# Which weight slabs of a decoder layer are cast ahead, and when the others are written back as bf16

## The chip, the cores and the metric

One Trainium2 chip, 8 NeuronCores. Each core runs the same program on one sequence of the batch (data parallel, nothing is exchanged between cores). The metric is device microseconds of the slowest core, for one execution of the program.

## The reference

One hybrid decoder layer over x of (8, 2048, 1024) in float32. All weights come in float32.

```python
h = rms_norm(x, g_mix); z = h @ w_in + b_in              # u_a 512, u_b 1024, two gates of 1024
y_a = s5_mixer(u_a)                                      # complex diagonal SSM, GELU, gated by w_glu
y_b = rglru_mixer(u_b)                                   # causal conv of 4, RG-LRU (linear scan in time)
merged = gate_a * (y_a @ w_a_out) + gate_b * (y_b @ w_b_out)
x = x + merged @ w_o
h2 = rms_norm(x, g_ffn)                                  # SwiGLU, hidden size 2816
x = x + (silu(h2 @ w_ffn_gate) * (h2 @ w_ffn_up)) @ w_ffn_down
gate_p = sigmoid(rms_norm(x, g_ple_gate) @ w_ple_gate + b_ple_gate)
x = x + gate_p * rms_norm(p @ w_ple, g_ple)              # embedding gate and embedding
return rms_norm(x, g_final)
```

## The kernel before

**Blocks.** A core works through its 2048 tokens in four blocks of 512 (`TB`, `NB`). In each block the stages follow one another: merge (`mg`, in block 0 `g0`, `h0`, `pa0`, `mg0`), the output projection (`wo`), norm and transposition (`nq`, `ns`, `nt`), SwiGLU in 22 column groups (`ffh` for groups 0 to 2, `ffm` for the others, `ffe` for the product on VectorE), the down projection in two halves of 512 columns (`dnm` for the first three slabs of a half, `dnt` for the last three, tile by tile), the embedding (`pe`, `pq`, `pa`), its gate (`pg`, `px`) and the final norm (`fq`, `pf`). The scans of the next block (S5: `ua`, `bi`, `sx`.., `sy`.., `bo`, `gl`; RG-LRU: `ub`, `lc`, `ri`, `lt`, `lg`, `lq`, `le`) are placed between the matmuls of this block's SwiGLU and down stages. Block 0's own scans run in the opening, ahead of the merge. `ri` makes the two gates of a pair of RG-LRU tiles, and ScalarE evicts them to buffers that become free when the pair before has been scanned and cast (`le`, L1403).

**One order.** `order()` writes out one list of steps by hand. Every engine walks this list and does its own part of each step, so each engine's program, and each DMA queue, is in the order of the list, and waits on semaphores in that order.

**Weight slabs.** The host lays all weights out as 64 entries of 128 x 2048 float32 (`wall`, 1 MB each): 22 SwiGLU entries (`E_FF`, gate and up of one column group), 12 down entries (`E_DN`, six for each half), one for the embedding (`E_PL`), four for its gate (`E_PG`), and others. On the core a slab is 128 x 2048 bf16 (512 KB), held in one of 9 slots. `slab_table` lists 260 uses of slabs in the order of the steps; use n goes to slot n mod 9, and may be loaded when the use n - 9 is done. There are four kinds of transfer:

- a cast: POOL's queue reads float32 from `wall` and writes bf16 into the slot (`issue`, L726, shown as `slot<-wall`);
- a put-back: SP's queue writes the slot to `w_bf` in DRAM (L710, `w_bf<-slot`), four steps or so later; the next load of that slot waits for it (`dcopy`);
- a fetch: SP's queue reads bf16 from `w_bf` into the slot (`fetch`, L638, `slot<-w_bf`), after it has waited for the entry's put-back;
- a cast ahead: POOL's queue casts `wall` to `w_bf`, DRAM to DRAM (L759, `w_bf<-wall`), one entry at each of 11 steps of block 0's opening (`ri` 0 to 7, `k6` 0 and 1, `sym` 0). A fetch of such an entry waits until all of them have landed (`dahead`).

Two constants say which entry goes which way. An entry in `AHEAD` is cast ahead and fetched in every block. An entry in `LATER` is cast in block 0 without a put-back, cast again in block 1 with a put-back, and fetched after that. Any other entry is cast and put back in block 0 and fetched in the later ones. Before, `AHEAD` holds the six down entries of the second half (52 to 57), `E_PL` and the four `E_PG`; `LATER` holds the 11 odd SwiGLU entries. In `build_nc` the choice is

```python
if entry in LATER and key[1] == 0:
    only_cast.append(n)
elif entry >= 0 and entry not in copy_of and entry not in AHEAD:
    copies[n % NSLOT] += 1
    copy_of[entry] = (n % NSLOT, copies[n % NSLOT])
    copied[n] = entry
```

Casts are queued at most four steps after their slot is free and at least one before their use, fetches at the step that frees the slot. SP has more in its queue: in block 0, step `bi` writes the turned S5 input of half a block to `u_rows` in DRAM (L670), waits until that has landed (L672) and reads it back with eight small DMAs (L674); `bo` does the like for the S5 output; `xl` loads x for a later block.

POOL does the roots of the norms (`root`, L731 and L733) and some casts on its engine, in the same order as its DMA issues.

Of the kernel before, what the change touches and what calls it, by code (L numbers as in the profile page):

```python
# [34 lines left out]
E_UA, E_UB, E_GA, E_PA, E_GB, E_PB, E_WO, E_FF, E_DN, E_PL, E_PG, E_GL, NENT = 0, 2, 6, 10, 12, 16, 20, 24, 46, 58, 59, 63, 64  # L35
# [2 lines left out]

HALF_COLS = ((1, 2), (0,))
LAST = (NB - 1, 3)  # L40
LATER = tuple(range(E_FF + 1, E_DN, 2))
AHEAD = tuple(range(E_DN + 6, E_DN + 12)) + (E_PL,) + tuple(range(E_PG, E_PG + 4))


def order():
# [304 lines left out]
def build_nc():  # L350
# [44 lines left out]
    for key, n in slab_of.items():  # L395
        entry = slabs[n][0]
# [4 lines that stand above are left out]
# [22 lines left out]
    with ExitStack() as es:  # L423
# [193 lines left out]
        def slot_free(e, n):  # L617

            end = slab_end[n - NSLOT]
            if isinstance(end, int):  # L620
                e.wait_ge(dn_pe, end)
            else:
                e.wait_ge(*fill_of(end))
            if n - NSLOT in copied:
                e.wait_ge(dcopy[n % NSLOT], 16 * copy_of[copied[n - NSLOT]][1])

        @block.sync
        def sp(e):
            def fetch(n):

                entry, size = slabs[n]
                slot_free(e, n)
                if entry in AHEAD:
                    e.wait_ge(dahead, 16 * len(AHEAD))
                else:
# [83 lines left out]
        def pool(e):  # L719
# [15 lines left out]
            for n, (kind, b, i, j) in enumerate(steps):  # L735
# [21 lines left out]
                elif b == 0 and (kind in ("ri", "k6") or kind == "sym" and i == 0):  # L757
                    entry = AHEAD[i if kind == "ri" else 8 + i if kind == "k6" else 10]
                    e.dma_start(out=wb_d[entry][:, 0:SLOT], in_=wall_d[entry]).then_inc(dahead, 16)  # L759
# [888 lines left out]
```

## Time and profile before

| | |
|---|---|
| time, median of 3 runs | 1185.58 us (1182.28 to 1187.06) |
| time of the profiled execution | 1182.63 us |
| its span on the slowest core (core 1) | 1181.1 us |
| spans of all cores | 1162.3 to 1181.1 us |
| TensorE busy | 1006.2 us (85%) |
| VectorE, ScalarE, POOL busy | 658.7 (56%), 522.8 (44%), 150.8 (13%) us |
| DMA moved | 204.08 MB, 173 GB/s in the mean |
| casts into slots, put-backs, fetches | 64, 53, 192 |

The time is that of the slowest core, and stands 1.5 us above its span in the profiled execution. A busy engine is one that works on an instruction; TensorE's matmuls are pipelined, so 85% is not its peak. Stages have different limits, so the shares are to be read by stretch of time: where an engine stands idle, the view names what released it. PEclk is TensorE's granted clock as a share of 2.4 GHz. The shares of the DMA queues are shares of the time of all 16 DMA engines.

### The profile page before, as it was taken

Reading aid. Unit: us, or ns where it says so; the run is one execution under the profiler, and the core shown is the slowest. Engines: PE = TensorE matmul, PEld = TensorE weight load, DVE = VectorE, ACT = ScalarE, POOL = GpSimd, SP = SyncE. Lnnn points to the kernel's source line nnn. Section 1 sums busy time; section 2 is a strip of 40 time slices with the busy share of each in tenths; the row PEclk is TensorE's granted clock in tenths of the full one; section 3 lists DMA queues with packets and bytes.
Section 4 is the critical chain, followed back from the end, with each engine's and each line's share of the span. In section 5 each row is a group of like instructions: output and inputs, shape, how many; then the busy total and the mean of one; then the engine's idle time right before and its main releaser. Section 6 shows DMA issues by size and latency. Waiting matters only on the chain.

```text
span 1181.1 us, 18358 instructions; the slowest of 8 cores (1162.3 to 1181.1 us)
## 1 busy us (share of the span) xinstructions
PE 1006.2 (85%) x5824; PEld 477.5 (40%) x5824; DVE 658.7 (56%) x984; ACT 522.8 (44%) x750; POOL 150.8 (13%) x278
## 2 busy tenths in 40 slices
PE   2548499878767988999989999999989999999995
PEld 1234244533223433446434444455434444554442
DVE  7799866254646463475863455756744463422135
ACT  3747643265543353236665453246673352321123
POOL 7111322011100120011000110000001110000011
PEclk9968789999878999999999999999999999999998
DMA  9999999989955855948874637746434458454421
GB/s 217 210 179 158 127 181 239 218 178 198 200 90 151 220 174 155 273 117 200 222 195 133 218 130 219 255 130 192 143 98 117 152 193 269 138 172 156 125 99 72
DMA packets 85566, 204.08 MB, mean 173 GB/s; under 512 B 33184, under 2 KB 36320, under 8 KB 85472
## 3 DMA queue, kind: packets, MB, share of 16 engines
q1 hardware_dynamic: 73152, 161.57, 43.7%
q0 software_dynamic: 11888, 40.74, 23.6%
q8 instruction: 50, 0.82, 0.3%
q10 hardware_dynamic: 432, 0.59, 0.2%
q14 instruction: 44, 0.36, 0.1%
HBM read 204.54 MB, written 44.83 MB: 211 GB/s over the span
## 4 chain that ended last, share of the span: by engine, by line
PE 52%; DVE 15%; issue 12%; DMA 9%; ACT 8%; SPq 2%; POOL 1%; DVEq 1%; ACTq 0%; POOLq 0%
PE ps L815 28%; PE ps L990 6%; DMA w_bf<-slot 4%; PE ps L1020 4%; PE ps L963 3%; PE ps L1000 3%; PE ps L975 3%; DVE lcx L1377 3%; DMA u_rows<-w 2%; PE ps L822 1%; DMA slot<-wall 1%; PE ps L1010 1%; ACT L1034 1%; DVE hm L1391 1%; DMA slot<-w_bf 1%
## 5 line engine op out<-in xcount | busy, mean ns | idle before, releaser
L815 PE MATMUL ps<-h,slot 128*128 128x512 bf16 x1216 | 277.0, 386 | 15.7 <-DMA slot<-wall 7.1
L815 PE MATMUL ps<-hm,slot 128*128 128x512 bf16 x896 | 218.6, 394 | 27.3 <-DVE stmp L1422 8.9
L815 PEld LDWEIGHTS ps<-h,slot 128*128 128x128 bf16 x1216 | 119.2, 99 | 166.1 <-issue 32.3
L1513 DVE TENSOR_TENSOR hid<-ftmp,ps 128x512 bf16<-128x512 f32 x88 | 59.3, 684 | 176.6 <-ACT ftmp L1034 116.9
L815 PEld LDWEIGHTS ps<-hm,slot 128*128 128x128 bf16 x896 | 87.9, 101 | 141.7 <-issue 49.4
L990 PE MATMUL ps<-slot,hid 128*128 128x512 bf16 x384 | 89.9, 391 | 7.6 <-DVE hid L1513 6.9
L1034 ACT ACTIVATE hid<-ps,hcol 128x512 f32<-128x512 f32 x58 | 39.4, 685 | 104.0 <-PE ps L815 104.0
L1034 ACT ACTIVATE ftmp<-ps 128x512 f32<-128x512 f32 x88 | 51.1, 597 | 70.2 <-PE ps L815 54.9
L1377 DVE SCALAR_TENSOR_TENSOR lcx<-a2r,colp_sb,lcx 128x512 f32<-128x512 bf16 (+1 forms) x96 | 74.2, 773 | 10.7 <-DVE lcx L1377 0.5
L726 POOL DMA_DIRECT2D slot<-wall x64 | 35.9, 564 | 320.1 <-PE ps L815 238.1
L1000 PE MATMUL ps<-slot,hid 128*128 128x512 bf16 x320 | 72.3, 379 | 0.0
L731 POOL TENSOR_SCALAR rcol<-stat 128x1 f32<-128x1 f32 x80 | 20.9, 262 | 397.7 <-ACT hid L1163 136.0
L1490 DVE SCALAR_TENSOR_TENSOR hid<-hid,ps 128x512 f32<-128x512 f32 x48 | 32.1, 683 | 58.3 <-PE ps L815 55.6
L1034 ACT ACTIVATE hm<-ps,hcol 128x512 f32<-128x512 f32 x48 | 31.7, 685 | 70.4 <-PE ps L842 40.2
L1020 PE MATMUL ps<-slot,h 128*128 128x512 bf16 x256 | 60.7, 380 | 0.4 <-DVE ftmp L1540 0.4
L990 PEld LDWEIGHTS ps<-slot,hid 128*128 128x128 bf16 x384 | 37.7, 100 | 56.7 <-issue 15.6
L815 PE MATMUL ps<-A,slot 128*128 128x512 bf16 x256 | 59.3, 379 | 0.0
L963 PE MATMUL ps<-slot,hid 128*128 128x512 bf16 x256 | 57.4, 379 | 1.1 <-DVE hid L1484 0.6
L1163 ACT ACTIVATE hid<-x_res 128x1024 bf16<-128x1024 f32 x32 | 33.7, 1054 | 48.0 <-DVE x_res L1497 24.5
L815 PE MATMUL ps<-w,slot 128*128 128x512 bf16 x192 | 47.8, 384 | 7.2 <-DVE ftmp L1523 3.8
L1034 ACT ACT_TABLE_LOAD x32 | 41.1, 1283 | 26.3 <-PE ps L975 15.7
L1034 ACT ACTIVATE a2r<-ps,colp_sb 128x512 bf16<-128x512 f32 x32 | 21.9, 684 | 66.0 <-PE ps L815 66.0
(203 smaller groups left out, 1371.8 us busy)
## 6 DMA issues: line engine op xcount, KB each, us to landing
slot<-w_bf SPq DMA_DIRECT2D x185, 512.0 KB, 5.2
slot<-wall POOLq DMA_DIRECT2D x63, 512.0 KB, 14.9
w_bf<-slot SPq DMA_DIRECT2D x52, 512.0 KB, 9.6
x_res<-x SPq DMA_DIRECT2D x16, 512.0 KB, 10.1
out<-x_res SPq DMA_DIRECT2D x15, 512.0 KB, 3.8
w_bf<-wall POOLq DMA_DIRECT2D x11, 512.0 KB, 22.4
stmp<-x SPq DMA_DIRECT2D x10, 512.0 KB, 7.6
gB<-gains SPq DMA_DIRECT2D x8, 512.0 KB, 7.1
```

What stands on the lines that cost most here:

```text
L726: e.dma_start(out=slots[n % NSLOT][:, 0:size], in_=src[:, 0:size]).then_inc(dcast[n % NSLOT], 16)
L815: mm = e.matmul(bank, lhsT=w[:, c0 + k * step:c0 + k * step + 128], rhs=rhs(k), start=(k == 0), stop=(k == kt - 1))
L963: mm = e.matmul(bank[:, hf * 512:(hf + 1) * 512], lhsT=blk(hid, k)[:, i * 128:(i + 1) * 128], rhs=w[:, (k % 4) * 512:(k % 4 + 1) * 512], s ...
L975: mm = e.matmul(bank[:, i * 256:(i + 1) * 256], lhsT=w[:, q * 1024 + k * 128:q * 1024 + (k + 1) * 128], rhs=blk(h2, k)[:, i * 256:(i + 1) ...
L990: mm = e.matmul(bank, lhsT=blk(hid, k)[:, tt * 128:(tt + 1) * 128], rhs=w[:, (k % 4) * 512:(k % 4 + 1) * 512], start=(k == 0), stop=False)
L1000: mm = e.matmul(bank, lhsT=blk(hid, k)[:, j * 128:(j + 1) * 128], rhs=w[:, (k % 4) * 512:(k % 4 + 1) * 512], start=False, stop=(k == 21))
L1020: e.matmul(half, lhsT=blk(h2, k)[:, i * 128:(i + 1) * 128], rhs=w[:, (k % 4) * 512:(k % 4 + 1) * 512], start=(k == 0), stop=False)
L1034: e.activation(out=out, in_=in_, func=func, **kw).then_inc(drained_by(group), 1)
L1163: e.activation(out=gate_tmp(0).bitcast(BF16), in_=xr_tile(j), func=AF.Square, accum_out=stat[:, w:w + 1]).then_inc(nq_a, 1)
L1377: e.scalar_tensor_tensor(out=acc if k < 3 else xcb[i % 2], in0=ub[:, k:k + TB], scalar=col(C_CONVW + 8 * k + i), in1=acc, op0=ALU.mult, op ...
L1490: e.scalar_tensor_tensor(out=t, in0=t, scalar=1.0, in1=bank_of((name, b, i)), op0=ALU.add, op1=ALU.mult).then_inc(drained_by((name, b, i)), 1)
L1513: e.tensor_tensor(out=blk(hid, i), in0=F(i % 2), in1=bank_of(("fu", b, i)), op=ALU.mult).then_inc(drained_by(("fu", b, i)), 1)
```

## The change

It exchanges entries between the two lists. `AHEAD` becomes the 11 odd SwiGLU entries: they are cast DRAM to DRAM in the opening, at the same 11 steps as the old ones, and fetched by SP in every block. `LATER` becomes the 11 even SwiGLU entries and the six down entries of the second half: they are cast in block 0 without a put-back, and cast and put back in block 1. `E_PL` and the four `E_PG` are in no list any more, so they are cast and put back in block 0. Order, slots, steps and arithmetic stay.

```diff
-LATER = tuple(range(E_FF + 1, E_DN, 2))
-AHEAD = tuple(range(E_DN + 6, E_DN + 12)) + (E_PL,) + tuple(range(E_PG, E_PG + 4))
+LATER = tuple(range(E_FF, E_DN, 2)) + tuple(range(E_DN + 6, E_DN + 12))
+AHEAD = tuple(range(E_FF + 1, E_DN, 2))
```

By block, the transfers of the entries that it touches (a cast reads 1 MB, the others 512 KB):

| | before | after |
|---|---|---|
| block 0, SwiGLU | 22 casts, 11 put-backs | 11 casts, 11 fetches |
| block 0, second half of down, embedding and gate | 11 fetches | 11 casts, 5 put-backs |
| block 1, SwiGLU | 11 casts, 11 put-backs, 11 fetches | the same, of the other entries |
| block 1, second half of down | 6 fetches | 6 casts, 6 put-backs |
| blocks 2 and 3 | fetches | fetches |

## Rows read from the trace of the kernel before

**Rows 1.** Spans and mean granted clock of the cores.
```profile
core 1: 1181.1 us, clock 0.945
core 2: 1162.3 us, clock 0.952
core 3: 1172.4 us, clock 0.951
```

**Rows 2.** TensorE's waits on core 1: engine, line, releaser: us, times, longest.
```profile
PE ps L815 <- DMA slot<-w_bf: 7.3, 2, 4.4
PE ps L815 <- DMA slot<-wall: 7.1, 1, 7.1
```

**Rows 3.** The same view, core 3.
```profile
PE ps L815 <- DMA slot<-wall: 5.1, 1, 5.1
```

**Rows 4.** Chain that ended last, 195 to 270 us: start, length, what.
```profile
220.28 19.45 DMA u_rows<-w
...
244.68 5.33 DMA w_bf<-slot
...
250.54 14.79 DMA slot<-wall
```

**Rows 5.** TensorE in order of time, core 1, 200 to 275 us: start, length.
```profile
202.51 0.61 PE L822 MATMUL ps<-ident_bf,xnf 128*128 128x128 bf16 x8 [0.55 <-DVE xnf L1509]
...
251.38 7.07 PE L815 MATMUL ps<-h,slot 128*128 128x512 bf16 x32
265.58 5.89 PE L815 MATMUL ps<-h,slot 128*128 128x512 bf16 x16 [7.12 <-DMA slot<-wall]
```

**Rows 6.** Stretch after the wait, core 1: busy us by engine, PEclk, DMA share, GB/s.
```profile
265.60:269.00 3.40, 3.40 (x9) 1.17 (x10) 2.75 (x7) 0.00 (x0) 0.00 (x0) 0.50 1.10 201
```

**Rows 7.** TensorE in order of time, core 2, 198 to 270 us.
```profile
202.04 0.61 PE L822 MATMUL ps<-ident_bf,xnf 128*128 128x128 bf16 x8
...
244.72 7.07 PE L815 MATMUL ps<-h,slot 128*128 128x512 bf16 x32
```

**Rows 8.** ScalarE in order of time, core 1, 262 to 280 us.
```profile
273.88 1.41 ACT L1034 ACTIVATE hm<-ps,hcol 128x512 f32<-128x512 f32 x2
```

**Rows 9.** ScalarE in order of time, core 2, 250 to 264 us.
```profile
261.38 1.27 ACT L1034 ACTIVATE hm<-ps,hcol 128x512 f32<-128x512 f32 x2 [0.23 <-DVE A L1403]
```

**Rows 10.** SP's DMA issues in order of time, core 1, 165 to 290 us.
```profile
248.03 0.37 SPq L670 DMA_DIRECT2D u_rows<-w  x1
272.63 5.95 SPq L674 DMA_DIRECT2D w<-u_rows  x8
```

**Rows 11.** DMA queues, 193 to 240 us: packets, MB, share of 16 engines.
```profile
q0 software_dynamic: 1008, 3.67, 51.2%
```

**Rows 12.** The same view, 284 to 320 us.
```profile
q0 software_dynamic: 1295, 4.74, 81.2%
q1 hardware_dynamic: 788, 2.89, 22.2%
```

**Rows 13.** Page, DMA issues of the whole run: count, KB, median us to landing.
```profile
slot<-w_bf SPq DMA_DIRECT2D x185, 512.0 KB, 5.2
```

**Rows 14.** SP's DMA issues in order of time, core 1, 384 to 412 us.
```profile
400.76 4.82 SPq L638 DMA_DIRECT2D slot<-w_bf  x6
```

**Rows 15.** TensorE in order of time, core 1, 404 to 430 us.
```profile
410.65 2.32 PE L1000 MATMUL ps<-slot,hid 128*128 128x512 bf16 x10
...
424.17 1.90 PE L1020 MATMUL ps<-slot,h 128*128 128x512 bf16 x8
```

**Rows 16.** DMA queues, 500 to 525 us.
```profile
q0 software_dynamic: 288, 1.05, 24.3%
```

**Rows 17.** The same view, 400 to 430 us.
```profile
q1 hardware_dynamic: 2172, 7.39, 83.7%
```

**Rows 18.** TensorE in order of time, core 1, 635 to 730 us.
```profile
661.19 2.32 PE L1000 MATMUL ps<-slot,hid 128*128 128x512 bf16 x10
...
678.57 2.32 PE L1000 MATMUL ps<-slot,hid 128*128 128x512 bf16 x10
```

## The prediction

> **What bounds the kernel now.** I read the spans of the cores first: the time is that of the slowest core, core 1 with 1181.1 us, while core 2 needs 1162.3 and core 3 1172.4 [rows 1]. All run the same program, so the 19 us between cores 1 and 2 are waits that one core has and the other has not. TensorE's waits name them. On core 1 its dense matmuls wait 14.4 us in all for slabs: 7.1 for a cast, 7.3 for two fetches [rows 2]; on core 3 the longest such wait is 5.1 [rows 3]. The chain of waits shows how the 7.1 arises. SP waits 19.45 us for the write of `u_rows` to land, only then issues the put-back of slab `ff 0`, this takes 5.33, only then may POOL cast `ff 8` into the same slot, and that takes 14.79 [rows 4]. The matmuls of `ffm 8` start at 265.58 after 7.12 us of nothing, and run slowly: 16 took 5.89 us, where 32 had taken 7.07 just before [rows 5]. The granted clock was 0.50 in the stretch after the wait, the lower of its two levels, 1.2 GHz [rows 6]. So a stall costs its length and some 2.3 us more (5.89 less half of 7.07). This is what the change can reach: DMA that is late in block 0's SwiGLU stage, some 60 us out of 1181.
>
> **Part 1, taken out of that stage: a gain.** The change turns 11 casts of block 0 (odd slabs) into fetches of bf16, and drops 11 put-backs there (even slabs). The put-back of `ff 0` is one, so the wait of 7.1 loses its cause. How much follows? Core 2 is the measure, since it hardly stalls here. From the transposition at 202 us to the start of `ffm 6` it took 244.72 - 202.04 = 42.7 us, core 1 took 251.38 - 202.51 = 48.9: 6.2 to gain [rows 5, 7]. From there to the eviction of the third gate pair (`ri 2`) core 1 took 273.88 - 251.38 = 22.5, core 2 261.38 - 244.72 = 16.7: 5.8 to gain [rows 5, 7 to 9]. More is not to be had: on core 2 that eviction was released by VectorE's cast at L1403, the end of the RG-LRU of the pair before, and not by TensorE [rows 9]. From here to the end of the stage, LRU pairs follow one another, so a gain up to `ri 2` stays, and a larger one is cut off. Ceiling: 12.0.
>
> What it gives back: odd slabs now stand in SP's queue, in order, behind the waits of step `bi`. The second `u_rows` write was issued at 248.03 and its wait ended at 272.63; eight small DMAs took 5.95 more [rows 10]. The fetch of `ff 9` stands right behind them. Fewer transfers run then. A cast keeps all 16 DMA engines busy for 3.44 us (51.2% of 47 us for 3.67 MB, which are 7 casts [rows 11]), a put-back or fetch for 1.45 (22.2% of 36 us for 2.89 MB, 5.5 transfers [rows 12]). Without three casts and two put-backs the wait of 24.6 should shrink by 13.2 to 11.4; it starts some 5 earlier, at 243 (by then two casts and two put-backs fewer, 9.8, against three fetches more, 4.4). So `ff 9` is asked for at 243 + 11.4 + 6 = 260.4 and lands 5.2 later, as the median fetch does [rows 13], at 265.6. TensorE wants it right behind `ri 2`, 12 earlier than before: 273.88 - 12 = 262. The 3.6 between come off: **-8.4**. Bounds: -12 with no wait, and +4.8 if the `u_rows` wait stays 24.6 (243 + 24.6 + 6 + 5.2 = 278.8, 16.8 after 262).
>
> **Part 2, brought into block 0's down and embedding-gate stages: a loss.** Six down slabs (52 to 57) and four `pg` slabs were fetches; now they are casts, `pl` too. `pl` and the first three down slabs have time: their slots come free one after the other while nothing else is cast. The others all wait for the same stretch. Down slabs 55 to 57 need slots whose put-backs land from 400.76 on, the moment when the first of the old fetches went out [rows 14], and the four `pg` casts queue behind them on POOL. Seven casts at 3.23 each (81.2% of 36 us for 4.74 MB, 9.04 casts [rows 12]) are 22.6 us of all engines. Two loads of x and two `ua` fetches of SP share them, 4 x 1.45 = 5.8, and half of the next three fetches, 2.2; 1.5 for the start. The last `pg` slab lands at 400.76 + 22.6 + 5.8 + 2.2 + 1.5 = 432.9. TensorE wants it in the middle of the second half of `pg 0`, at 424.17 + 0.86 = 425.0 [rows 15]: it is late by 7.9. The down slabs are late by two or so before that (`dnt` starts at 410.65 [rows 15]), which is contained in the 7.9. With the slow clock after it, 2.3: **+10.2**. Bounds: at 3.04 a cast (24.3% of 25 us for two [rows 16]) and only the four others, 427.9, so +2.9 without a clock loss; at 3.44 [rows 11] and 1.78 a transfer (83.7% of 30 us for 14.1 [rows 17]), all seven in full, 438.9: +13.9, with the clock +16.2.
>
> The Trainium skill (DMA: Bandwidth & Descriptors, Anatomy of one DMA, the SWDGE path) gives a fit of about 2.0 us fixed plus the bytes at 436 GB/s. Taken for the 1.05 MB that a cast reads, seven in a row would be an estimated 2.0 + 7 x 2.4 = 18.8 us in place of 22.6, and the last slab 4 earlier. This trace has 3.04 to 3.44 a cast, so the sum goes by the rows.
>
> POOL's own issue costs nothing that shows, the roots of the norms that now stand behind blocked casts are some 5 us late at worst, behind the same stall. The five put-backs of `pl` and `pg` are issued while TensorE works on `pg 1` to `pg 3`, and their slots are refilled only after `pg 3`. If that cover is gone, block 1's first fetches are late by them, 5 x 1.45 = 7.
>
> **Part 3, block 1: small.** Odd and even change places in the SwiGLU stage: 11 casts, 11 put-backs and 11 fetches as before, so nothing. Six down slabs are cast and put back in place of fetched. Three of them get their slots when `dnt 3` of the first half ends, 661.19 + 2.16 = 663.4, and the third is wanted two slabs' use into `dnt 0` of the second half, 678.57 + 1.7 = 680.3 [rows 18]. Three casts, 9.7, some four other transfers, 5.8, and 0.8 land it at 679.7. I take **+1**; with 3.44, six others at 1.78 and 0.8 it would be 685, so 0 to 5.
>
> The opening keeps its 11 DRAM to DRAM casts at the same steps, only of other slabs. They are wanted earlier, from step `mg0 1` on in place of the down stage, but the last is issued at `sym 0`, some 50 steps ahead, and SP's fetch before that one waits for a put-back anyway: 0. If that cover is gone, the first SwiGLU slab is late, and block 0 with it. Blocks 2 and 3 don't change.
>
> **Sum.** -8.4 + 10.2 + 1 = +2.8 on the profiled execution, whose span is 1181.1 and whose time is 1182.6. The median of the runs shown is 1185.6, 3 above it, so **1188**. The other cores hold the maximum up: core 3 can gain at most about its 5.1, say 3, pays the same 11.2, and comes to 1172.4 + 8.2 = 1180.6, close to core 1's 1183.9. That is why a larger gain on core 1 alone would not help much.
>
> **Rivals.**
> 1. *The late casts are nearly hidden.* At 3.04 a cast and little beside them, part 2 is 2.9, and part 1 gives 12. Core 1: 1181.1 - 12 + 2.9 = 1172; core 3: 1172.4 - 5.1 + 2.9 = 1170. Against before -9, so 1177, faster. For it: the cores are some 12 us apart by then (`ri 2` at 273.88 and 261.38 [rows 8, 9]), so fewer of them cast at once. Against: no stretch has casts under 3.0. It decides where the last `pg` slab lands before 429. The fit of the Trainium skill above (same page and section) points this way, with an estimated landing at 429.
> 2. *The casts come in slower.* At the upper bound part 2 is +16.2: 1188 + 6 = 1194. For it: loads and fetches of block 1's start fall into the same stretch, and it is denser than any now.
> 3. *SP's queue takes the place of the put-back.* If the second `u_rows` wait doesn't shrink, `ff 9` is late by 16.8 and part 1 is a loss of 4.8: 4.8 + 11.2 = +16, 1201. Against: its length is that of what stands before it, and much of that goes.
>
> **Chances.** Forecast 0.54, rival 1 0.17, rival 2 0.21, rival 3 0.08. No measurement of this kernel tells less than about 0.5% (6 us) from no change; the forecast lies within that, rivals 2 and 3 beyond it above, rival 1 below: faster 0.17, same 0.54, slower 0.29. The likeliest case by itself spans 1181 to 1193; the range for 8 in 10 reaches to rival 1 and past rival 2, 1177 to 1198.
>
> **What would show it.** Part 1: no wait for a slab of over 3 us before 300 us on any core, `ri 2` evicted some 10 earlier on core 1 and `ff 9` landing within 5 of its use. Part 2: seven casts between 390 and 435 that land 3 to 4 us apart, and a wait of TensorE for one in `pg 0` of 5 to 8 us, followed by slow matmuls. Part 3: no more than 3 us at `dnt 0` of block 1. The prediction is wrong if that wait in `pg 0` is missing (rival 1), if it is over 10 (rival 2), or if odd fetches are waited for in the SwiGLU stage (rival 3).

## The result, and the profile after

In the first comparison the changed kernel took 1200.84 us (median of four runs), the kernel before 1186.32 in the same series: a ratio of 1.0117, 95% interval 1.0076 to 1.0157. A second series (run 2 below) gave 1.0100 (1.0064 to 1.0137). So the change costs about 12 to 14 us. Ratios leave out executions in which the cores of a die ran at a lower clock and the time was longer. The forecast was 1188, the upper end of its range 1198: slower than the range holds.

The spans and mean granted clocks of the cores in the profiled execution after, whose time is 1196.93 us [rows 1 are those of before]:

```profile
core 1: 1184.2 us, clock 0.947
core 2: 1182.1 us, clock 0.945
core 3: 1168.2 us, clock 0.952
core 4: 1195.4 us, clock 0.924
...
core 7: 1187.6 us, clock 0.944
```

Core 4 ends last, and its clock is the lowest. But that is not what makes the change slow: the profile of run 2 has no core below 0.942 and still takes 1199.44 us. I read core 1, as before, and keep core 4's clock for the end.

**The SwiGLU stage of block 0**, TensorE on core 1 in order of time [rows 5]:

```profile
206.68 0.61 PE L822 MATMUL ps<-ident_bf,xnf 128*128 128x128 bf16 x8 [3.26 <-DVE xnf L1509]
...
249.34 10.52 PE L815 MATMUL ps<-h,slot 128*128 128x512 bf16 x48
...
268.48 6.09 PE L815 MATMUL ps<-h,slot 128*128 128x512 bf16 x16 [5.58 <-DMA slot<-w_bf]
```

The wait of 7.12 us for a cast is gone: where 32 matmuls ran and the engine then stood still, 48 run without a break. Two waits stand around the gain. The transposition waits 3.26 us for the norm (0.55 before), and `ffm 9` waits 5.58 for its fetch and then runs slowly, 16 matmuls in 6.09 (32 took 7.07 in the kernel before). The eviction of the third pair of gates on ScalarE, which was at 273.88 [rows 8], and SP's issues [rows 10]:

```profile
265.99 1.27 ACT L1034 ACTIVATE hm<-ps,hcol 128x512 f32<-128x512 f32 x2 [3.61 <-DVE A L1403]
```

```profile
243.16 1.47 SPq L670 DMA_DIRECT2D u_rows<-w  x1
253.00 4.76 SPq L674 DMA_DIRECT2D w<-u_rows  x8
257.91 3.58 SPq L638 DMA_DIRECT2D slot<-w_bf  x5
```

**Down and embedding gate of block 0**: the same core's waits for transfers from 380 to 445 us, and the DMA queues from 400 to 432 us (packets, MB, share of 16 engines). Before, no slab was waited for between 398 and 440 us.

```profile
PE ps L1020 <- DMA slot<-wall: 5.7, 3, 3.1
PE ps L1000 <- DMA slot<-wall: 1.5, 1, 1.5
PE ps L815 <- DMA w<-z_rows: 0.9, 1, 0.9
```

```profile
q0 software_dynamic: 992, 3.34, 63.5%
q1 hardware_dynamic: 1052, 3.86, 35.6%
```

3.34 MB are 6.4 casts of 0.52 MB, in 63.5% of 32 us: 3.19 us of all 16 engines each. The two queues together fill the engines.

**Block 1's down stage.** The waits on core 1 from 640 to 700 us, first before, then after:

```profile
PE ps L815 <- DVE ftmp L1523: 2.1, 1, 2.1
PE ps L822 <- DVE xnf L1509: 1.2, 1, 1.2
```

```profile
PE ps L815 <- DVE ftmp L1523: 3.4, 1, 3.4
PE ps L822 <- DVE xnf L1509: 3.1, 1, 3.1
```

No slab is waited for. But two waits for VectorE are longer, 3.2 us in sum. This looks small beside the rest; the runs show that it is the part that was forecast worst.

### The profile page after: what moved, and what is told of

Same layout as the page of the kernel before. It is cut to its first block, busy times and chain, and to the rows that moved or that the text cites. A ratio compares the mean times of both kernels' runs of the same rounds, so it can differ in the third digit from the quotient of the medians.

```text
span 1195.4 us, 18259 instructions; the slowest of 8 cores (1168.2 to 1195.4 us)
## 1 busy us (share of the span) xinstructions
PE 1022.2 (86%) x5731; PEld 485.2 (41%) x5824; DVE 655.8 (55%) x984; ACT 523.5 (44%) x750; POOL 152.0 (13%) x284
## 3 DMA queue, kind: packets, MB, share of 16 engines
q1 hardware_dynamic: 72288, 158.69, 41.9%
## 4 chain that ended last, share of the span: by engine, by line
PE 57%; DVE 12%; issue 12%; ACT 8%; DMA 7%; SPq 1%; POOL 1%; DVEq 1%; ACTq 0%; POOLq 0%
PE ps L815 32%; PE ps L963 5%; PE ps L990 4%; PE ps L1020 4%; PE ps L975 4%; DVE lcx L1377 2%; PE ps L1000 2%; DMA slot<-wall 2%; PE ps L822 2%; DMA x_res<-x 2%; DMA stmp<-x 2%; ACT L1034 1%; PE ps L920 1%; ACT hm L1034 1%; PE ps L915 1%
## 5 line engine op out<-in xcount | busy, mean ns | idle before, releaser
L815 PE MATMUL ps<-h,slot 128*128 128x512 bf16 x1185 | 271.3, 385 | 11.6 <-ACT ftmp L1034 6.7
L815 PE MATMUL ps<-hm,slot 128*128 128x512 bf16 x875 | 225.6, 409 | 23.1 <-DVE stmp L1422 8.8
L815 PEld LDWEIGHTS ps<-hm,slot 128*128 128x128 bf16 x896 | 90.4, 103 | 143.1 <-issue 70.5
L990 PE MATMUL ps<-slot,hid 128*128 128x512 bf16 x375 | 88.4, 390 | 7.5 <-DVE hid L1513 6.2
L726 POOL DMA_DIRECT2D slot<-wall x70 | 39.8, 570 | 365.2 <-PE ps L815 243.9
L1000 PE MATMUL ps<-slot,hid 128*128 128x512 bf16 x315 | 74.4, 387 | 1.9 <-DMA slot<-wall 1.6
L1020 PE MATMUL ps<-slot,h 128*128 128x512 bf16 x249 | 62.7, 393 | 6.4 <-DMA slot<-wall 5.7
L1034 ACT ACTIVATE hm<-ps,hcol 128x512 f32<-128x512 f32 x48 | 31.7, 686 | 71.1 <-PE ps L842 37.8
L815 PE MATMUL ps<-A,slot 128*128 128x512 bf16 x251 | 62.0, 393 | 0.4
L1490 DVE SCALAR_TENSOR_TENSOR hid<-hid,ps 128x512 f32<-128x512 f32 x48 | 32.1, 683 | 52.5 <-PE ps L815 49.8
L963 PE MATMUL ps<-slot,hid 128*128 128x512 bf16 x249 | 59.3, 393 | 1.0 <-DVE hid L1492 0.4
L815 PE MATMUL ps<-w,slot 128*128 128x512 bf16 x187 | 48.3, 393 | 11.6 <-DVE ftmp L1523 5.5
L1509 DVE SCALAR_TENSOR_TENSOR xnf<-x_res,rcol,gB 128x1024 bf16<-128x1024 f32 x32 | 41.0, 1280 | 13.9 <-POOL rcol L733 13.9
## 6 DMA issues: line engine op xcount, KB each, us to landing
w_bf<-slot SPq DMA_DIRECT2D x51, 512.0 KB, 11.6
```

What stands on the lines that cost most here:

```text
L726: e.dma_start(out=slots[n % NSLOT][:, 0:size], in_=src[:, 0:size]).then_inc(dcast[n % NSLOT], 16)
L815: mm = e.matmul(bank, lhsT=w[:, c0 + k * step:c0 + k * step + 128], rhs=rhs(k), start=(k == 0), stop=(k == kt - 1))
L963: mm = e.matmul(bank[:, hf * 512:(hf + 1) * 512], lhsT=blk(hid, k)[:, i * 128:(i + 1) * 128], rhs=w[:, (k % 4) * 512:(k % 4 + 1) * 512], s ...
L990: mm = e.matmul(bank, lhsT=blk(hid, k)[:, tt * 128:(tt + 1) * 128], rhs=w[:, (k % 4) * 512:(k % 4 + 1) * 512], start=(k == 0), stop=False)
L1000: mm = e.matmul(bank, lhsT=blk(hid, k)[:, j * 128:(j + 1) * 128], rhs=w[:, (k % 4) * 512:(k % 4 + 1) * 512], start=False, stop=(k == 21))
L1020: e.matmul(half, lhsT=blk(h2, k)[:, i * 128:(i + 1) * 128], rhs=w[:, (k % 4) * 512:(k % 4 + 1) * 512], start=(k == 0), stop=False)
```

## The experiments

Two measures recur. *Ratio* is the time over that of the kernel before in the same series, with its 95% interval; 1% is 11.9 us. *Mean core* is the span, averaged over the eight cores and over the runs that the comparison uses, less the same of the kernel before: it tells what an average core pays, while the ratio goes by the slowest. In each trace I also took the time between the starts of two of TensorE's matmuls, averaged over the six cores whose records are complete: the 1900th to the 2200th (block 0, from the down stage into the gate stage) and the 3200th to the 3400th (block 1, second half of the down stage).

| run | ratio (interval) | mean core, us | 1900 to 2200, us | 3200 to 3400, us |
|---|---|---|---|---|
| 1 before, again | 0.9992 (0.9973 to 1.0011) | +0.2 | 62.7 | 44.1 |
| 2 changed, again | 1.0100 (1.0064 to 1.0137) | +10.3 | 72.3 | 45.4 |
| 3 part 1 alone | 0.9922 (0.9895 to 0.9948) | -6.4 | 62.8 | 42.2 |
| 4 parts 2 and 3 alone | 1.0148 (1.0121 to 1.0176) | +14.6 | 74.1 | 46.4 |
| 5 down slabs of part 2, and 3 | 1.0121 (1.0091 to 1.0150) | +10.1 | 68.7 | 48.2 |
| 6 pl and pg of part 2 | 1.0110 (1.0087 to 1.0133) | +10.0 | 71.1 | 43.7 |
| 7 as run 4, half casts | 1.0070 (1.0040 to 1.0099) | +6.3 | 62.2 | 46.9 |
| 8 part 3 alone | 1.0085 (1.0052 to 1.0117) | +6.8 | 62.7 | 49.6 |
| 9 as run 8, square later | 1.0057 (1.0030 to 1.0084) | +3.8 | 62.7 | 45.0 |
| 10 before, square later | 0.9973 (0.9955 to 0.9991) | -2.1 | 62.7 | 41.8 |
| 11 changed, square later | 1.0079 (1.0049 to 1.0110) | +9.0 | 71.7 | 43.7 |
| 12 changed, no part 3 | 1.0044 (1.0019 to 1.0069) | +6.1 | 71.4 | 41.9 |
| 13 changed, root first | 1.0155 (1.0124 to 1.0186) | +15.5 | 71.9 | 46.4 |

The profiles of the kernel before and of the changed kernel have 62.4 and 70.1 in the fourth column, 42.6 and 45.8 in the fifth. Differences between runs of different series carry an uncertainty of some 4 to 5 us. The diffs below are shortened: sets of entries stand in words, and helper lines are left out.

**Runs 1 and 2: is it the clock?** Both kernels unchanged.

> The kernel before, unchanged, for the granted clock of each core in several executions. In the profile of the changed kernel cores 4 and 5 had a mean granted clock of 0.924 and 0.929, and 0.81 from 165 to 265 us, where the other six had 1.00. Theory A (the change fills TensorE in block 0's SwiGLU stage, and the lower clock follows from that): no core below 0.94 in any execution here, 1182 to 1187 us. Theory B (the chip grants the lower clock to some cores in some executions, whatever the change does): pairs of cores at 0.92 to 0.93 here as well, as often as with the change, and the spans of those cores 8 to 15 us above the rest.

> The changed kernel, unchanged, on the same chip as the kernel before. Both theories: about 1197 to 1205 us if some cores have 0.92 to 0.93. Theory A: such cores in nearly every execution, none with the kernel before. Theory B: as many as with the kernel before; and where all cores are above 0.94, about 1188 us, the largest span of an undisturbed core in the profile of after (core 7, 1187.6).

Neither theory held whole. Theory A asks for such cores in nearly every execution with the change. In the first comparison all five executions of the changed kernel had two to six cores at 0.92 to 0.93, but of the six here only one had a pair at 0.92 (1206.76 us). Theory B asks for them with the kernel before as well: there is none in this series, and one execution in the series of runs 11 and 12. So whether the change brings the lower clock stays open. But the other five executions here, with all cores above 0.935, took 1194.68 to 1200.32, still 1% up, where theory B had 1188. The clock does not explain the loss.

**Runs 3 and 4: each side alone.**

```diff
 # run 3, on the changed kernel
-LATER = even SwiGLU + down 52..57
+LATER = even SwiGLU
+STAND = {down 52..57, pl, pg: the eleven odd SwiGLU entries}   # fetched in their place
 # run 4, on the kernel before
-LATER = odd SwiGLU
-AHEAD = down 52..57, pl, pg
+LATER = odd SwiGLU + down 52..57
+AHEAD = ()     # the opening's eleven casts go to a spare tensor
```

> Part 1 without part 2: odd SwiGLU slabs cast DRAM to DRAM in the opening, even ones without put-backs in block 0; the six down slabs, pl and pg are fetched as before, but the data fetched is that of odd SwiGLU slabs, since their own casts are left out (so the numbers of the down and embedding stages are not those of the reference; sizes, waits and transfers are). The prediction's step: 8.4 us below before on the slowest core, so 1177. From the rows of after, without its waits for casts in pg 0 and in the down stage (4 to 7 us, and some 2 of slow clock): core 7 at 1187.6 - 9 = 1179. Theory A: cores 4 and 5 keep the clock of 0.81 in the SwiGLU stage, 1195.4 - 7 = 1188. Theory B: 1177 to 1180 where no core has the lower clock.

> Parts 2 and 3 without part 1: SwiGLU as before; the six down slabs, pl and pg are cast in block 0 and the DRAM to DRAM casts of the opening go to a spare tensor that nothing reads. The prediction's step: 10.2 + 1 above before, so 1194. From the waits that the profile of after shows for these casts (4.2 to 7.2 us, and 2.3 of slow clock): 6.5 to 9.5 above, 1189 to 1192. Theory A: no core at a lower clock in the SwiGLU stage. Theory B: as often as in the kernel before.

Part 1 alone gains 9.3 us (6.2 to 12.5), where the step said 8.4. Parts 2 and 3 alone lose 17.6 (14.4 to 20.9), where the steps said 11.2: most of the error is there. No core of either profile had a low clock.

**Runs 5 and 6: part 2 in two halves**, on the kernel before.

```diff
 # run 5
+LATER = odd SwiGLU + down 52..57;  AHEAD = pl, pg
 # run 6
+LATER = odd SwiGLU;                AHEAD = down 52..57
 # both: opening casts of the entries left out go to the spare tensor
```

> Of part 2 the six down slabs alone (with part 3), on the kernel before: pl and pg stay cast in the opening and fetched, the six down slabs are cast in block 0 and their casts of the opening go to a spare tensor that nothing reads. Theory A, as the prediction has it (seven casts in one row, of which the last pg slab is waited for): three late casts alone are 2 to 3 late at dnt, and with part 3 the sum is 3 to 6 above before, 1192 to 1195. Theory B (the down slabs and block 1 are what costs): 10 to 17 above, 1199 to 1206.

> Of part 2 pl and the four pg slabs alone, on the kernel before: the down slabs stay cast in the opening and fetched. Theory A: without the three down casts ahead of them the last pg slab lands 3 x 4.2 = 12.6 earlier (in the changed kernel the casts here land 4.1 to 4.4 us apart), about when it is wanted: 0 to 4 above before, 1188 to 1193. If the two halves of part 2 add up (17.7 in all on the slowest core) and the first half is 3 to 6, this one is 12 to 15, 1200 to 1203.

Run 5 (the down slabs, and part 3) costs 14.4 us, run 6 (`pl` and `pg`) 13.1, and together they cost 17.6: they neither add up nor hide behind each other as theory A had it. The trace of run 6 shows what it missed. Only `pl` and `pg` are cast, yet what is waited for are the fetches of the down slabs, on core 3 from 380 to 445 us:

```profile
PE ps L1002 <- DMA slot<-w_bf: 7.7, 2, 5.2
```

These fetches go out together with the four casts. Issues and median us to landing there, 400 to 430 us; over the whole run before, a fetch took 5.2 [rows 13]:

```profile
slot<-wall POOLq DMA_DIRECT2D x4, 512.0 KB, 15.0
slot<-w_bf SPq DMA_DIRECT2D x4, 512.0 KB, 15.7
stmp<-x SPq DMA_DIRECT2D x2, 512.0 KB, 18.5
```

All three kinds took 15 to 18.5 us, so what was wanted first paid for all that was in flight. Run 5's fifth column (48.2, against 43.7 of run 6, which has no part 3) points to block 1 as well. With part 3 at the 10.1 of run 8, some 4 of run 5's 14.4 are left for its down slabs.

**Run 7: volume or order?** On run 4:

```diff
+if entry in SPARE and n < slab_of[("dn", 1, 0, 0)]:   # block 0's casts of part 2
+    size //= 2
```

> Part 2 and 3 alone, as in that run, but the block 0 casts of the six down slabs, of pl and of the four pg slabs move only half of their columns (the other half of the slot keeps old data, so the numbers of these stages are not the reference's). Queue order, slots, waits and put-backs stay. Theory V (the stage waits for the volume that the DMA engines have to move between 400 and 437 us: seven casts landed 4.1 to 4.4 us apart): the casts land some 2 us apart, the waits in the down and pg stages of block 0 fall from 11.6 in all to 0 to 3, and the time to 1191 to 1195, with part 3's 3 left. Theory O (order: the slots come free late, since the put-backs land at 402 to 404 and the queues are in order): 1200 or more.

On core 0, from 380 to 445 us, no slab is waited for any more:

```profile
PE ps L826 <- DVE xnf L1513: 1.9, 2, 1.3
PE ps L819 <- ACT hm L1038: 1.7, 1, 1.7
PE ps L1024 <- DVE ftmp L1544: 0.6, 1, 0.6
```

The stretch falls from 74.1 to 62.2, as without part 2. So theory V holds: volume it is; queues, slots and put-backs were the same. Run 4 less run 7 is 9.3 us for part 2. But 8.3 us are left where I had expected 3.

**Run 8: part 3 alone**, on the kernel before.

```diff
+BLOCK1 = down 52..57   # the opening casts them to a spare tensor, block 0 fetches them from there,
+                       # block 1 casts and puts them back; block 0's transfers stay as they were
```

> Part 3 alone, on the kernel before: block 0 fetches the six down slabs from a spare tensor that the opening's casts fill, so nothing of block 0 changes; in block 1 they are cast and put back in place of fetched. The prediction's step: +1 (0 to 5), 1188 to 1190. From the profiles: the stretch of block 1's second down half took 45.4 to 48.3 us in the four runs that have part 3, and 42.2 to 44.1 in those that have not, so +3 on the mean core, and 1190 to 1192.

10.1 us (6.2 to 13.9) in place of 1, about the 8.3 that run 7 had left. On core 2 the four engines tell the chain, ScalarE, GpSimd, VectorE and TensorE in order of time (start, length, idle time before and its releaser):

```profile
659.12 1.06 ACT L1093 ACTIVATE lcx<-stmp 128x1024 bf16<-128x1024 f32 x1 [11.23 <-DMA stmp<-x]
...
660.18 1.00 ACT L1186 ACTIVATE ftmp<-ps 128x1024 bf16<-128x1024 f32 x1
```

```profile
660.44 0.19 POOL L735 TENSOR_SCALAR rcol<-stat 128x1 f32<-128x1 f32 x1 [10.38 <-ACT lcx L1093]
...
661.43 0.19 POOL L735 TENSOR_SCALAR rcol<-stat 128x1 f32<-128x1 f32 x1
```

```profile
662.43 1.28 DVE L1527 SCALAR_TENSOR_TENSOR ftmp<-ps,rcol,gC 128x1024 f32<-128x1024 f32 x1 [10.64 <-POOL rcol L737]
```

```profile
663.86 3.17 PE L819 MATMUL ps<-w,slot 128*128 128x512 bf16 x8 [9.85 <-DVE ftmp L1527]
```

Read it upwards. TensorE's `glm` needs the bank that VectorE's `pa 1, 1` empties; `pa` needs a root on GpSimd; that root stands behind the root of an x tile of block 3 (`xq 3, 0`), and on ScalarE the embedding's square (L1186) stands behind the square of that tile (L1093), which waits for SP's load of x. That load takes 9.8 us here, next to the new casts, and 5.6 on core 1 before. It is also issued later: SP first waits for its `z_rows` writes to land, so the load goes out 3.5 us after the start of the embedding's matmuls (649.14 and 645.65), and on core 1 before at the same time (648.97 and 648.98). The two make up ScalarE's longer wait (11.2 here, 3.5 there). Issues and median us to landing from 640 to 680 us, first run 8's core 2, then core 1 before:

```profile
slot<-wall POOLq DMA_DIRECT2D x5, 512.0 KB, 9.8
stmp<-x SPq DMA_DIRECT2D x4, 512.0 KB, 10.8
...
z_rows<-w SPq DMA_DIRECT2D x7, 32.0 KB, 5.7
```

```profile
stmp<-x SPq DMA_DIRECT2D x4, 512.0 KB, 6.0
z_rows<-w SPq DMA_DIRECT2D x8, 32.0 KB, 2.5
```

An x load takes 10.8 us in place of 6.0, a write of `z_rows` 5.7 in place of 2.5. The Trainium skill (DMA: Bandwidth & Descriptors, Issuing engines are not separate DMA queues) says that DMAs started by different engines end up on the same 16 DMA engines and interleave there. The rows fit that: SP's loads take 4.8 us more beside GpSimd's casts.

**Runs 9 and 10: take the chain away**, with part 3 and without.

```diff
-("D4", (("xq", 0),)), ("D5", (("xq", 1), ("xs", 0), ("xl", 2)))
+("D5", (("xq", 0), ("xq", 1), ("xs", 0), ("xl", 2)))    # xq 3, 0 behind pe, pq, pa 1, 1
```

> Part 3 alone with one step moved: the square of the first x tile of block 3 (xq 3, 0) stands behind the embedding steps pe, pq, pa 1, 1 of block 1, not ahead of them, on ScalarE, GpSimd and VectorE. In the profile of part 3 alone ScalarE waited 11.2 us for that x load (it shares the DMA engines with three down casts and took 9.8 us, 6.0 in the kernel before), the embedding's square stood behind it, and TensorE's glm waited 9.8 us for ftmp on that core, 2.1 to 5.5 on the others. Theory X (that chain is what part 3 costs): the wait for ftmp falls below 2 us on all cores, and the time by 3 to 7 us, from 1198.6 to 1192 to 1196. Theory R (the casts cost where the second norm's roots stand behind them, or the late x tile is only waited for at its next user, VectorE's scaling): within 2 us of part 3 alone, 1197 to 1200.

> The kernel before with the same step moved, as control. The wait for ftmp is 1.6 to 3.7 us there. Theory X: 0 to 2 us below the kernel before. Theory R: no change.

Core 3 of run 9, 640 to 700 us:

```profile
PE ps L826 <- DVE xnf L1513: 3.1, 1, 3.1
PE ps L819 <- DVE ftmp L1527: 1.7, 1, 1.7
```

The wait for `ftmp` is 1.7 to 1.9 us on all cores (2.1 to 9.8 in run 8), and the stretch of block 1 falls by 4.6 us, where the same move takes 0.8 to 2.3 off the kernel before. In it 3.2 are left over run 10. They stand in the second wait, for `xnf` (3.1 here, 1.2 before), the norm ahead of the gate, and in slow matmuls behind it. The trace shows a chain of the same kind there, from a later x tile. On core 2 of run 9 (ScalarE, then TensorE):

```profile
672.92 1.06 ACT L1093 ACTIVATE lcx<-stmp 128x1024 bf16<-128x1024 f32 x1 [5.49 <-DMA stmp<-x]
```

```profile
682.03 0.61 PE L826 MATMUL ps<-ident_bf,xnf 128*128 128x128 bf16 x8 [3.97 <-DVE xnf L1513]
```

The square of that tile again stands ahead of an embedding square, and through its root, the residual and the norm's square the delay reaches `xnf`. On all eight cores of runs 8 and 9 ScalarE waits 2.8 to 5.9 us for this load and TensorE 1.4 to 4.0 for `xnf`; in run 10 the load is waited for 1.4 at most and `xnf` 1.25 on every core. No run moved this second square.

So in the stretch the traces show theory X, at two tiles in place of one. The times don't: run 9 is 3.3 us below run 8, but the control, run 10, is 3.2 (1.1 to 5.3) below the kernel before, where the chain stood too, at 1.6 to 3.7. The gain with part 3 is not larger than without, within some 5 us, so how much of the 10.1 goes by the first chain is not settled. Run 10 may beat both kernels; 0.27% is less than the bound of 0.5%, but its interval ends below 1.

**Runs 11 and 12: the same in the changed kernel.** Run 11 has the edit of run 9. Run 12 leaves out part 3:

```diff
+STAND = {down 52..57: six of the odd SwiGLU entries}   # from block 1 on fetched in their place
```

> The changed kernel with the square of the first x tile of block 3 behind the embedding steps of block 1, as in the two runs before. If part 3's chain through ScalarE's order works in the changed kernel as it does alone: 2 to 4 us below the changed kernel, so 0.7 to 0.9% above before, 1195 to 1197. If not: 1.0 to 1.2% above, 1198 to 1201.

> The changed kernel without part 3: parts 1 and 2 as they are; from block 1 on the six down slabs are fetched (the data is that of odd SwiGLU slabs, since their own bf16 copies are left out, so the down stages of blocks 1 to 3 are not the reference's). If the prediction's steps for parts 1 and 2 hold, -8.4 + 10.2 = +1.8, and only part 3 was mis-sized: 1188 to 1191, 0.0 to 0.4% above before. If parts 1 and 2 cost more together: over 0.7%, 1195 or more.

Run 12 is 5.2 us above before (2.3 to 8.2). Against 11.9 and 13.9 for the changed kernel, part 3 costs 6.7 to 8.7 there, each within some 5 us. Its fifth column is 41.9, no worse than before. Run 11 gains 2.5 to 4.5, as forecast, but no more than the move gains without part 3 (3.2). Parts 1 and 2 cost 5.2 together, more than their forecast of 1.8, which lies just outside the interval.

**Run 13: the norm ahead of the feed-forward.** On the changed kernel, the cast of slab 0 behind the second root:

```diff
+if n == slab_of[("ff", 0, 0)]:
+    begun[n] = steps.index(("nq", 0, 0, 1))
```

> The changed kernel with one cast moved on GpSimd: that of SwiGLU slab 0, which waits for the put-back of the third pb slab, is issued behind the second root of the norm ahead of the feed-forward (nq 0, 1) and not ahead of the first. In the changed kernel the transpositions of that norm wait 2.9 to 6.4 us near 203 us on seven or eight of the cores, in the kernel before 0 to 4.8 and on half of them. Theory A (the wait is the roots' place behind that cast, and it is what takes back most of part 1's gain in block 0): the wait is under 1 us, and the time 4 to 6 us below the changed kernel, 1193 to 1195. Theory B (the stage is held by something else, or the gain is lost at the next slab): within 2 us of the changed kernel, 1197 to 1200, with longer waits for the first SwiGLU slabs.

The wait for the norm is gone, and the time is 4.5 to 6.5 us worse, not better. Core 3, 196 to 290 us, first run 2, then run 13:

```profile
PE ps L822 <- DVE xnf L1509: 6.4, 1, 6.4
...
PE ps L815 <- DMA slot<-w_bf: 0.8, 1, 0.8
```

```profile
PE ps L817 <- DMA slot<-w_bf: 12.2, 2, 6.8
```

The stall moved to the fetches and grew, more than either theory had it. So a TensorE that is 6 us earlier waits for SP's queue; why it then waits longer than it gained, no run shows.

**Four attempts at a better version.** Run 14 adds to run 13 that SwiGLU slabs 9 and 11, the fetches behind `bi`, are cast in block 0. Run 15 keeps part 1 and casts the eleven entries of part 2 DRAM to DRAM near 300 and 330 us. Run 16 takes run 14's two moves and casts five of the eleven there. Run 17 casts seven of them there and three more in block 1.

```diff
 # run 14
+BEHIND_BI = (E_FF + 9, E_FF + 11)          # in LATER, not in AHEAD
 # run 15
+SOON = down 52..57, pl, pg;  SOON_AT = {("ff", 0, 20): 4 of them, ("dn", 0, 0, 3): 7}
 # run 16
+SOON = down 57, pg (behind ff 20);  AHEAD = nine odd entries + down 55, 56;  LATER += down 52..54
 # run 17
+SOON_AT = {("ff", 0, 20): 4, ("dn", 0, 0, 3): 3, ("ff", 1, 0): down 52..54}
```

> The changed kernel with the cast of SwiGLU slab 0 behind the second root, as in the run before, and SwiGLU slabs 9 and 11, whose fetches stand behind step bi on SP, cast by GpSimd in block 0 (their two casts of the opening go to a spare tensor). With the root first alone the norm's wait was gone but slab 9 was waited for, 4.3 to 9.4 us near 266 us. Theory A (SP's queue behind the u_rows waits is what caps part 1): no such wait; against the run with the root first alone 10 us less on the mean core, 1194 to 1196, below the changed kernel's 1199. Theory B (casts in slots of the same stretch come as late as the fetch): 1199 or more, with a wait of over 4 us for a cast there.

> Part 1 kept, part 2 and part 3 taken back with right data: as in the changed kernel, but the six down slabs, pl and the four pg slabs are cast DRAM to DRAM too, four behind the cast of the last even SwiGLU slab and seven behind that of the down slab 51, where the DMA engines of the changed kernel have a busy share of 0.12 to 0.6 (280 to 340 us), and then fetched as in the kernel before. Theory A (part 2 is what costs; part 1 gains as in the run of part 1 alone): 1179 us, no wait for a slab in pg 0. Theory B (the casts only move: eleven of 3.4 us, 37 us, press on the slabs of the down stage instead): 1188 or more, with waits for slabs between 320 and 400 us.

> A version that keeps part 1 and avoids the rest: slab 0's cast behind the second root; SwiGLU slabs 9 and 11 cast in block 0; down slabs 55 and 56 take their two places in the opening; down slab 57 and the four pg slabs are cast DRAM to DRAM behind the last even SwiGLU slab's cast, near 300 us, where the DMA engines have room (five of 4.4 to 5.0 us, as measured with eleven); down slabs 52 to 54 and pl are cast in block 0, which had time. If part 1 gains its full 12 on the slow cores and nothing is given back: 1174 to 1178. If five such casts still press on the slabs of the down stage: 1183 to 1188. If slab 9 or its neighbours are late in any way: above 1188.

> Part 1 as in the changed kernel, without part 3 and without the late casts of part 2: down slabs 52 to 54 and pl are cast in block 0 (in time), slabs 55 to 57 and the four pg slabs are cast DRAM to DRAM, four behind the last even SwiGLU slab's cast (near 300 us) and three behind down slab 51's (near 320 us), and fetched; slabs 52 to 54 get their bf16 copy by DRAM to DRAM casts early in block 1's SwiGLU stage (near 515 us, DMA share 0.48 there) and are fetched in block 1. If part 3 and the late casts were the whole loss: as part 1 alone, 1177 to 1181, 0.7 to 0.9% below before. If the seven casts press on the z_rows transfers as the eleven did: 1184 to 1188.

Ratios: run 14 1.0152 (1.0112 to 1.0193), run 15 1.0014 (0.9994 to 1.0034), run 16 1.0045 (1.0020 to 1.0071), run 17 1.0044 (1.0015 to 1.0073). None keeps part 1's gain: the stretch from the 1000th to the 1600th matmul (block 0, from the output projection through most of SwiGLU) takes 135.6 to 139.2 us in these four, and 133.1 with part 1 alone. In run 14 core 3 still waits 9.3 us for fetches from 196 to 290 us, 7.5 of it at an RG-LRU slab on SP's queue: the time of theory B, but by a fetch and not by a cast. In run 15 TensorE waits for a transfer that was never in question, on core 3 from 380 to 420 us; the queue of casts, 295 to 380 us, says why:

```profile
PE ps L824 <- DMA w<-z_rows: 3.7, 1, 3.7
```

```profile
q0 software_dynamic: 2777, 9.54, 89.3%
```

89.3% of 85 us is 75.9. The casts into slots there come to seven whole ones, 23 us at 3.3, so the eleven from DRAM to DRAM took an estimated 4.8 each, and the S5 scan's `z_rows` writes took 11.6 us beside them (1.9 on core 3 of the kernel before, 340 to 400 us). In run 16 fetches are waited for in block 0's SwiGLU on all eight cores, 3.0 to 9.9 us in all, the last of its three cases. It has also kept three of part 3's casts, and its core 4 waits 13.3 us for `ftmp` in block 1:

```profile
PE ps L825 <- DVE ftmp L1533: 13.3, 1, 13.3
```

## Why the prediction failed

**The step that failed is part 3**, "I take +1; (...) so 0 to 5". It measured 10.1 us (6.2 to 13.9) alone, and 6.7 to 8.7 in the changed kernel. The prediction counted the landing of the third down slab against its use at `dnt 0`, and that was right: no slab is waited for there by more than 0.3 us, as its own sign asked. But it let the other transfers delay the casts, and not the casts the others. The casts also delay transfers that were there, x loads and `z_rows` writes on SP's queue, and x loads stand ahead of the embedding's norm on ScalarE, GpSimd and VectorE. The order of the steps turns a late tile that nobody needs yet into a wait of TensorE. In the stretch where part 3 acts, run 9 takes the first such wait away and with it 4.6 us of the 5.5 to 7.8 that run 8 has more than runs 1 and 10; the second, for `xnf`, was seen and not taken away. How the 10 us of the whole time divide, the times don't tell: with the first square moved in both kernels, part 3 still costs 10.0 (run 9 less run 10).

**Part 1** was near in size: 9.3 measured alone, 8.4 forecast. On core 1 its two gains came as worked out. From the transposition to `ffm 6` it now takes 249.34 - 206.68 = 42.7 us, 6.2 less; from there to the eviction 265.99 - 249.34 = 16.7, 5.8 less, and the eviction is released by VectorE's cast, the cut-off that the ceiling of 12.0 went by. SP's second wait for `u_rows` began at 243.16 (243 forecast), lasted to 253.00 (254.4), and the fetch of `ff 9` went out at 257.91 (260.4). It then took 10.2 us in place of the median 5.2, and was 5.6 late in place of 3.6, with 2.6 more of slow matmuls. What was missed is the norm ahead of it: the 0 for the opening stands against a wait of 3.26 in place of 0.55 on core 1, 6.4 on core 3 of run 2. Its roots stand behind a cast that waits for a put-back. Run 13 shows that its removal alone buys nothing. And the agreement is in part luck, as the term was sized on core 1, which had more to gain than most. Averaged over the cores with complete records, the stretch from the 1000th to the 1600th matmul, which part 1 acts on, takes 131.0 to 138.7 us, 136.0 in the mean, in the nine traces that have it as before (before and runs 1 and 4 to 10), and 130.5 to 133.1, 131.7 in the mean, in the five with part 1 as changed (after and runs 2, 3, 11 and 12): 4.3 less. The kernel before's own profile, from which the prediction read, is the quickest of its nine there.

**Part 2** was near in size too: 10.2 forecast, 9.3 by run 4 less run 7, 7.5 by run 4 less run 8. The seven casts were issued from 398.05 on, and the last wait for one ended at 429.16: 31.1 us, forecast 32.1. They took 3.19 each for a whole one; down slab 57 is half a slab (256 KB), which the sum counted whole, 1.6 us too much. The fit of the Trainium skill (DMA: Bandwidth & Descriptors, Anatomy of one DMA, the SWDGE path), an estimated 2.4 a cast, was too low here. The waits of core 1 are 7.2 (forecast 7.9), but in four pieces that begin in the down stage. The working held for these seven casts and not in general: for four of them alone it gave 0 to 4 (run 6), and 13.1 were measured, as the fetches beside them came late.

**The sum.** Of the rivals, the third came in small: `ff 9` is waited for on two of eight cores, 5.6 and 6.8 us, and not 16.8. The first and second did not come. Parts 1 and 2 together measured +5.2 (2.3 to 8.2), where the terms give +1.8 and the runs of each part alone -1.8 to 0 (-9.3 and 7.5 to 9.3). So some 5 us may belong to their working together, with an uncertainty about as large. The traces show no such thing: with both parts (after and runs 2, 11 and 12) the stretch from the 1000th to the 1600th matmul takes 130.5 to 132.1 us, no more than with part 1 alone (133.1), and the fourth column is 70.1 to 72.3, no more than without part 1 (74.1, run 4). The two stretches add up to some +3 to +5 on an average core, near the +5.2; this is a reading, and no run tests it.

Core 1 by itself came out at 1184.2 us, and the prediction had 1183.9 for it. That is luck. By the starts of the same matmuls in its two profiles it is 2.7 later at the 1000th, gains 6.2 up to the 1600th, loses 7.0 from the 1900th to the 2200th, makes up 5.1 of them by the 3000th, and loses 4.6 from the 3200th to the 3400th. The time goes by the slowest core, and that is another one now: core 7 alone went from 1164.5 to 1187.6.

## What to carry to other kernels

When a transfer is added to a busy stretch, list what else is in flight there, and follow each of those to its first reader and to everything that stands in order behind that reader: the victim need not be the slab that was added. Look at the mean core beside the slowest: for part 3 they paid 6.8 and 10.1 (6.2 to 13.9), for part 1 they gained 6.4 and 9.3 (6.2 to 12.5). Such differences lie within the intervals here; that the slowest of eight also collects the spread is a reading of them. And a stall that is removed can come back at the next item of a queue, as in run 13.

## What the runs showed of the hardware

A granted clock that is neither of TensorE's two levels (0.50 and 1.00, 1.2 and 2.4 GHz): in the first profile of the changed kernel, cores 4 and 5 had 0.81 from 165 to 265 us, with TensorE busy nearly all the time, and the other six had none of it. No other profile of this case shows it. Cores 4 and 3 from 200 to 230 us (busy us by engine, PEclk, DMA share, GB/s):

```profile
200.00:230.00 30.00, 29.75 (x168) 16.65 (x169) 11.99 (x11) 11.56 (x16) 4.80 (x11) 0.81 0.87 243
```

```profile
200.00:230.00 30.00, 27.21 (x191) 17.77 (x192) 10.95 (x14) 11.56 (x16) 5.62 (x12) 0.94 1.02 240
```

The Trainium skill (TensorE: Matmul & The Clock Gate, Part 1) describes such a third state, 13/16 of full speed, as a current limit that takes a whole die. The level agrees; here it held two cores of a die and left the other two (0.947 and 0.944 in the mean). In another execution of the same comparison (1205.67 us) all four cores of that die had mean clocks of 0.920 to 0.929; no profile shows at which level.

A cast of a whole slab into a slot took 3.19 us of all 16 engines (400 to 432 us in the changed kernel), and one from DRAM to DRAM an estimated 4.8 (run 15).
